# Modulation moved to the mixer's end, three feed-forward blocks opened at once, and sample units alternated with the last prompt group

### Which function is being tuned?

```python
def hybrid_layer(x, c, past_k, past_v, s0, dn_buf, ffn_buf, ...weights):
    mod = (jax.nn.silu(c) @ w_ada + b_ada)[:, None, :]
    sh1, sc1, gt1, sh2, sc2, gt2 = jnp.split(mod, N_MOD, axis=-1)   # 6 x 1024
    h = rms_norm(x, g_attn_norm) * (1.0 + sc1) + sh1
    proj = h @ w_in                                   # 1024 -> 3592
    ...
    o_sb = rms_norm(sb_attention(q, k_all, v_all, sb_bias, q_offset), g_sb_out)   # 8 heads x 64
    qkv_c, new_dn_buf = causal_dwconv(qkv_dn, dn_buf, w_dn_conv)
    ...
    o_dn, s_new = gated_delta_rule(qd, kd, vd, beta, log_a, s0)                   # 4 heads x 128
    o_dn = rms_norm(o_dn, g_dn_out) * silu(z_gate)
    mixed = jnp.concatenate([o_sb, o_dn], axis=-1)
    x = x + gt1 * (mixed @ w_out)
    h2 = rms_norm(x, g_ffn_norm) * (1.0 + sc2) + sh2
    up, new_ffn_buf = causal_dwconv(h2 @ w_up, ffn_buf, w_ffn_conv)   # 1024 -> 5632, width 3
    u, gate = jnp.split(up, 2, axis=-1)
    x = x + gt2 * ((jax.nn.silu(gate) * u) @ w_down)                  # 2816 -> 1024
    return x, k, v, s_new, new_dn_buf, new_ffn_buf
# prompt: 4 x 4096 tokens, no cache; samples: 128 x 8 tokens, 2048 cached tokens each, in pages
```

### What does the change do?

- Mixer: the modulation's buffers leave the arena and lie over buffers of the projection, so `th_mod` waits for the last projection, convolution and gate; attention (`th_kv`) waits for the samples' delta state instead of for the modulation. The priorities of the threads and some modelled costs are new, and the gate buffer is declared free (`zf`) one step earlier.
- Feed-forward start: the rows of the halo are loaded by transfers issued in parallel and cleared by DVE instead of POOL; halo, first and second block run as three threads with buffers of their own; the weight loads become a thread in another order; POOL's transfers have a ring of 32 semaphores instead of 16.
- Feed-forward end: the sample group's units alternate with the last prompt group's. A sample unit's convolution copies its columns behind the saved two and uses two operations over all eight positions in place of four over parts; the activations are kept, and the sample's down-projection runs in one piece at the end.

```diff
-    def __init__(self, nc, n_dma_sems=16):
+    def __init__(self, nc, n_dma_sems={"sp": 16, "pool": 32}):
...
-            self.free[op.eng] = t0 + 0.1
+            self.free[op.eng] = t0 + (0.95 if op.eng == "pool" else 0.34)
...
         def th_mod():
-            yield need("sdn")
-            for t in mod_t:
-                t.alias(sdn_t)
+            yield need(("proj", NP - 1))
+            yield need(("conv", 3 * NP - 1))
+            yield need(("silu", 3 * NP - 1))
+            for ts_, olds in ((wm, [Cc[0], Ee]), (scE, [hT[0]]), (mbd + [mgv], [hT[1]]), ([mmt], [rec[0]])):
+                for t in ts_:
+                    t.alias(olds)
...
         def th_kv():
-            yield need("mod")
+            yield need("sdn")
             for t in kvr + ets + att + R:
-                t.alias(mod_t)
+                t.alias(sdn_t)
...
-        self.s.run([(th_conv(), 0.0), (th_w(), 0.2), (th_sload(), 0.0), (th_dng(), 0.0), (th_proj(), 0.0), (th_sfront(), -0.3), (th_dno(), 0.4), (th_x(), 0.8), (th_dnm(), 0.1), (th_norm(), 0.0), (th_mod(), 0.5), (th_halo(), 0.5), (th_a2(), 0.3), (th_a1(), 0.3), (th_kv(), -0.2), (th_sample(), 0.5), (th_dns(), 0.0), (th_silu(), 0.8)])
+        self.s.run([(th_conv(), 0.0), (th_w(), 0.3), (th_sload(), 0.3), (th_dno(), 0.4), (th_dng(), 0.2), (th_x(), 0.3), (th_proj(), 0.0), (th_halo(), 0.5), (th_dnm(), 0.3), (th_a2(), 0.3), (th_mod(), 0.4), (th_sample(), 0.5), (th_sfront(), -0.3), (th_dns(), 0.0), (th_silu(), 0.8), (th_norm(), 0.4), (th_kv(), -0.2), (th_a1(), 0.4)])
...
-            for u in range(11):
-                self.dma(self.wdn[u][:], wd[u], writes=[self.wdn[u]], queue="pool")
-                if u < 6:
-                    self.wload(u + 5)
...
+        bufs = [(xt, mixb, yt, ssq[0], rstd[0]), (cf[0], e2b, xr, ssq[1], rstd[1]), (cf[1], a2b, yo, ssq[2], rstd[2])]
+        x1, mb = cf[1], a2b
+        self.E("dve", "memset", [], [x1], x1[:], 0.0)
+        self.E("dve", "memset", [], [mb], mb[:], 0.0)
+        self.dma_par([(x1[2 * q_:2 * q_ + 2, :], i["xp"][(4 * q_ + 2) * 128 - 2:(4 * q_ + 2) * 128, :]) for q_ in range(c.NQ)], [], x1)
...
-            if k < 0:
-                self.E("pool", "memset", [], [x1], x1[:], 0.0)
-                self.E("pool", "memset", [], [mixb], mixb[:], 0.0)
-                for q_ in range(c.NQ):
-                    r0 = (4 * q_ + 2) * 128 - 2
-                    self.dma(x1[2 * q_:2 * q_ + 2, :], i["xp"][r0:r0 + 2, :], writes=[x1])
...
+        def thread_h():
+            yield from block_a(0, -1, h2T[1], 130, hsub[1][2], bufs[2])
+        def thread_k():
+            yield from block_a(3, 1, h2T[0], 130, hsub[0][2], bufs[1])
...
+        def thread_w():
+            for u in range(11):
+                if u < 6:
+                    self.wload(u + 5)
+                    yield
+                self.dma(self.wdn[u][:], wd[u], writes=[self.wdn[u]], queue="pool")
...
+        LAG = 4
+        seq = [(gr, u) for gr in range(NG - 1) for u in range(11)] + [(NG - 1, u) for u in range(LAG)]
+        for u in range(11 - LAG):
+            seq += [(NG, u), (NG - 1, u + LAG)]
+        seq += [(NG, u) for u in range(11 - LAG, 11)]
...
-                            for kk, o_, src, t_ in ((1, c3[:, :, 1:8], g3[:, :, 0:7], g), (0, c3[:, :, 2:8], g3[:, :, 0:6], g),
-                                                    (1, c3[:, :, 0:1], f3[:, :, 1:2], FH), (0, c3[:, :, 0:2], f3, FH)):
-                                self.E("dve", "scalar_tensor_tensor", [t_, self.wfc, Cs], [Cs], ...)
-                            self.E("dve", "tensor_copy", [g], [FH], out=f3, in_=g3[:, :, 6:8])
+                        self.E("pool", "tensor_copy", [FH], [X], out=X[:, :, 0:2], in_=f3)
+                        self.act(X[:, :, 2:10], s3(g[:, 0:128]), AF.Copy, [g], [X])
+                        self.act(Cs[:, q, 0:128], g[:, 0:128], AF.Copy, [g, self.wfc], [Cs], scale=self.wfc[:, 2, ch:ch + 1])
+                        self.give(g)
+                        for kk in (1, 0):
+                            self.E("dve", "scalar_tensor_tensor", [X, self.wfc, Cs], [Cs], out=c3, in0=X[:, :, kk:kk + 8], ...)
+                        self.E("pool", "tensor_copy", [X], [FH], out=f3, in_=X[:, :, 8:10])
```

More of the change, by code:

```diff
@@ L260, in emit @@
                     dma_sems[q] = [st.enter_context(nc.semaphore("d_%s_%d" % (q, i)))
-                                   for i in range(self.n_dma_sems)]
+                                   for i in range(self.n_dma_sems[q])]
             for e in self.ops:
@@ L401, in cost @@
         two = all(x.dtype != F32 for x in [out] + ins)
-        return 0.15 + n * (0.00056 if two else 0.00106)
+        return 0.16 + n * (0.00056 if two else 0.00112)
     def E(self, eng, meth, reads, writes, *a, **kw):
@@ L462, in fence @@
             d = [o for o in s.ops[q] if o.is_dma]
-            for o in d[-s.n_dma_sems:]:
+            for o in d[-s.n_dma_sems.get(q, 1):]:
                 f.add(o)
@@ L880, in prompt @@
         hb = ring(1, "hb", [128, D], BF16) * 2
-        hT = ring(2, "hT", [128, DC, 259], BF16)
+        HR = sb("HR", [128, 2 * DC * 259], BF16)
+        hT = [Tile(HR[:, k * 2072:(k + 1) * 2072].rearrange("p (a b) -> p a b", a=DC), "hT") for k in range(2)]
         sm = ring(2, "sm", [128, 16], F32)
@@ L1360, in prompt @@
         sdn_t = [S8[1], S8b, vnm, KQ]
[L1361 to L1365, removed]
+        ceb = CE[:].bitcast(BF16)
+        h0f = HR[:, 0:2072]
+        wm = [Tile(ceb[:, k * 2048:(k + 1) * 2048], "wm") for k in range(2)]
+        scE = [Tile(h0f[:, k * 1024:(k + 1) * 1024], "scE") for k in range(2)]
+        h1w = HR[:, 2072:4120].bitcast(F32)
+        mbd = [Tile(h1w[:, k * 256:(k + 1) * 256], "mbd") for k in range(2)]
+        mgv = Tile(h1w[:, 512:768], "mgv")
+        mmt = Tile(rec[0][:].rearrange("p a b -> p (a b)")[:, 0:1024].bitcast(F32), "mmt")
         tabs = Tile(of[:], "tabs")
@@ L2037, in block_a @@
             yield
-            g = yield from self.take()
+            g = yield from self.take(mixb)
             tb = g[:, :].bitcast(BF16)
@@ L2046, in block_a @@
             for n in range(2):
-                g = yield from self.take()
+                g = yield from self.take(ht)
                 for dc in range(DC):
-                    self.mm(g[:, :], mT[:, dc, :], self.wout[:, dc, n * 512:(n + 1) * 512], dc == 0, dc == DC - 1, [H, self.wout], [g])
+                    self.mm(g[:, :], mT[:, dc, :], self.wout[:, dc, n * 512:(n + 1) * 512], dc == 0, dc == DC - 1, [ht, self.wout], [g])
                 yield
@@ L2070, in block_a @@
                 yield
-            g = yield from self.take()
+            g = yield from self.take(hb)
             tb = g[:, :].bitcast(BF16)
@@ L2075, in block_a, with thread_a @@
             yield
[L2076 to L2081, removed]
+            t3 = tb.rearrange("p (a b) -> p a b", a=DC)
+            if k >= 0:
+                self.act(mT, t3, AF.Copy, [g], [ht])
+            else:
+                self.act(hal[:], t3[:, :, 0:2 * c.NQ], AF.Copy, [g], [hal])
+                self.act(hal[:, :, 0:2], t3[:, :, 0:2], AF.Copy, [g, self.bvd], [hal], scale=self.bvd[:, 1:2])
             self.give(g)
             yield
+        def thread_h():
+            yield from block_a(0, -1, h2T[1], 130, hsub[1][2], bufs[2])
+            post("hal")
+            yield
+        def thread_k():
+            yield from block_a(3, 1, h2T[0], 130, hsub[0][2], bufs[1])
+            post("k1")
+            yield
+        def thread_a():
             for gr in range(NG):
-                H = h2T[gr % 2]
+                H, hs = h2T[gr % 2], hsub[gr % 2]
                 if gr >= 2:
                     yield need(("up", gr - 2))
-                self.E("dve", "tensor_copy", [hal], [H], out=H[:, :, 0:2], in_=hal[:, :, 2 * gr:2 * gr + 2])
+                yield from block_a(4 * gr + 2, 2 * gr, H, 2, hs[1], bufs[0])
+                yield need("hal")
+                self.E("dve", "tensor_copy", [hal], [hs[0]], out=H[:, :, 0:2], in_=hal[:, :, 2 * gr:2 * gr + 2])
                 yield
[L2090 to L2095, removed]
+                if gr == 0:
+                    yield need("k1")
+                else:
+                    yield from block_a(4 * gr + 3, 2 * gr + 1, H, 130, hs[2], bufs[0])
                 post(("h2T", gr))
@@ L2099, in thread_a @@
             yield need(("up", NG - 2))
[L2100 to L2103, removed]
+            yield from block_a(0, c.NOUT, h2T[NG % 2], 2, hsub[NG % 2][1], bufs[0])
             post(("h2T", NG))
             yield
+        wd = i["w_down"].rearrange("(u q p) n -> u p q n", p=128, q=2)
+        def thread_w():
+            for u in range(11):
+                if u < 6:
+                    self.wload(u + 5)
+                    yield
+                self.dma(self.wdn[u][:], wd[u], writes=[self.wdn[u]], queue="pool")
+                yield
+        LAG = 4
[3 more added lines that the diff above has]
+        seq += [(NG, u) for u in range(11 - LAG, 11)]
```

(107 more changed lines are left out.)

83 lines of the change are left out of this document (31 added, 52 removed).

### What did one profiled run look like?

How to read it: one execution, slowest core, us unless ns; L and a number is a source line. 1 busy time by engine, 2 the same in 40 slices (tenths; PEclk the granted TensorE clock), 3 DMA queues, 4 the chain that set the end, 5 groups by cost and what they waited for, 6 DMA issues and landing times.

```text
span 3621.5 us, 71782 instructions; the slowest of 8 cores (3578.1 to 3621.5 us)
## 1 busy us (share of the span) xinstructions
PE 2695.5 (74%) x23179; PEld 1947.5 (54%) x23179; DVE 2116.5 (58%) x4552; ACT 2065.8 (57%) x3650; POOL 968.5 (27%) x844
## 2 busy tenths in 40 slices
PE   2356787887888888888898887666622788888874
PEld 1144566666666666666676666444411555555542
DVE  3467566666666676666766565333310566676675
ACT  0233334764775777787777785677811555555532
POOL 1233333232233232322232223111121233333310
PEclk9577999998999999999999999887855899999996
DMA  9213655223222232223232329555676111111100
GB/s 173 56 42 94 110 116 114 53 67 74 59 79 55 69 80 64 76 61 75 61 72 61 78 74 141 119 133 123 133 124 105 47 54 53 65 65 62 65 31 20
DMA packets 201444, 289.81 MB, mean 80 GB/s; under 512 B 32048, under 2 KB 147588, under 8 KB 201079
## 3 DMA queue, kind: packets, MB, share of 16 engines
q0 software_dynamic: 67184, 106.46, 19.1%
q1 hardware_dynamic: 133895, 178.77, 16.2%
HBM read 337.01 MB, written 54.60 MB: 108 GB/s over the span
## 4 chain that ended last, share of the span: by engine, by line
PE 45%; DVE 19%; ACT 13%; issue 12%; DMA 7%; POOL 3%; DVEq 1%; SPq 1%; ACTq 0%; POOLq 0%
PE pt L411 19%; PE po L411 13%; PE z L411 10%; ACT AR L418 5%; DVE C L407 5%; DVE Cc L407 3%; PE pt L415 2%; DVE sc L407 2%; DVE AR L407 2%; ACT Fc L418 1%; ACT C L418 1%; DMA xt<-xp 1%; DVE PTn L407 1%; PE po L415 1%; DVE MT L407 1%
## 5 line engine op out<-in xcount | busy, mean ns | idle before, releaser
L418 ACT ACTIVATE AR<-z 128x1024 bf16<-128x1024 f32 (+1 forms) x576 | 564.8, 995 | 153.1 <-PE z L411 84.9
L411 PE MATMUL z<-AR,cbf 128*128 128x512 bf16 (+1 forms) x1120 | 313.7, 400 | 51.7 <-ACT AR L418 34.8
L418 ACT ACTIVATE AR<-AR 128x1024 bf16<-128x1024 bf16 (+3 forms) x299 | 304.7, 1019 | 19.4 <-DVE AR L407 3.8
L407 DVE TENSOR_TENSOR AR<-AR 128x1024 bf16<-128x1024 bf16 x256 | 204.9, 800 | 83.1 <-ACT AR L418 69.1
L407 DVE SCALAR_TENSOR_TENSOR C<-pt,wfc,C 128x256 f32<-128x256 f32 (+2 forms) x394 | 183.0, 466 | 104.0 <-ACT C L418 81.9
L407 DVE SCALAR_TENSOR_TENSOR C<-po,wfc,C 128x256 f32<-128x256 f32 (+2 forms) x398 | 182.8, 462 | 80.7 <-ACT C L418 58.9
L407 DVE SCALAR_TENSOR_TENSOR Cc<-pt,wdc,Cc 128x256 f32<-128x256 f32 (+1 forms) x366 | 166.5, 455 | 93.0 <-ACT Cc L418 73.1
L407 POOL TENSOR_TENSOR E<-E,C 128x512 f32<-128x512 f32 (+1 forms) x99 | 119.5, 1207 | 355.1 <-DVE C L407 302.5
L1859 POOL DMA_INDIRECT SK<-cache_k,s_idx x64 | 68.2, 1066 | 530.6 <-PE z L411 281.2
L411 PE MATMUL z<-wdn,A 128*128 128x512 bf16 x748 | 194.5, 406 | 15.3 <-DVE A L407 11.9
L411 PE MATMUL po<-AR 128*128 128x64 bf16 (+1 forms) x2368 | 137.0, 204 | 78.7 <-ACT AR L418 39.1
(11 more groups left out here) (513 smaller groups left out, 6789.8 us busy)
## 6 DMA issues: line engine op xcount, KB each, us to landing
AR<-krec SPq DMA_DIRECT2D x288, 192.0 KB
xt<-xp SPq DMA_DIRECT2D x48, 512.0 KB
krec<-rec SPq DMA_DIRECT2D x32, 384.0 KB
xt<-krec SPq DMA_DIRECT2D x30, 384.0 KB
x1d<-xt SPq DMA_DIRECT2D x17, 512.0 KB
xr<-x1d SPq DMA_DIRECT2D x34, 256.0 KB
AR<-w_ada POOLq DMA_DIRECT2D x16, 512.0 KB, 9.7
yp<-yo SPq DMA_DIRECT2D x32, 256.0 KB
```

Source lines behind the costliest of these rows:

```text
L407: return self.s.add(eng, lambda e: getattr(e, meth)(*a, **kw), reads, writes, occ=self.cost(eng, out, ins))
L411: return self.s.add("pe", lambda e: e.matmul(out, lhsT=lhsT, rhs=rhs, start=start, stop=stop, skip_group_check=skip), reads, writes, occ=n ...
L418: return self.s.add("act", lambda e: e.activation(out=out, in_=in_, func=func, **kw), reads, writes, occ=self.cost("act", out, [in_]))
```

### How long did it take before?

| | before |
|---|---|
| median time | 3619.68 us |
| profiled execution | 3623.06 us |
| its span, slowest core (others 3578.1 to 3616.3) | 3621.5 us |
| busy over the span | PE 74%, DVE 58%, ACT 57%, POOL 27% |
| 400 to 560 us: busy PE, ACT (sum of four 40 us windows) | 126.85, 58.45 us |
| 2280 to 2480 us: busy PE, ACT (two 100 us windows) | 133.41, 145.85 us |
| 2680 to 2760 us: busy PE; DMA share | 6.27 us; 1.19 and 1.10 |
| 2840 to 2880 us: busy PE, DVE | 34.81, 27.32 us |
| 3540 to 3580 us: busy PE, DVE | 24.40, 28.25 us |

### Did it help?

The kernel now needs 4.5% less time.

The changed kernel takes 3458.57 us (median of 4 runs, 3449.34 to 3502.03) against 3620.89 us before: a ratio of 0.9546, 95% interval 0.9519 to 0.9572, so 4.5% faster, 162 us. The ratio leaves out executions in which half of the chip ran at a lower clock; the medians include them. The forecast was 3440 us, 3365 to 3530.

The account below looks back on a forecast made before the run. The prediction took waits at three places, not one full engine, as the bound. Feed-forward start 95, its end 50 and mixer 40 us sum to 185, so 3435 us; it predicted 3440 us, range 3365 to 3530.

Parts of the forecast that it names:

- Mixer, forecast 40 us: Mixer: attention starts some 200 us earlier, about 24 units worth up to 95 us; busy PE and returning modulation leave 40.
- The forecast's strongest way to the other side: Mixer: attention displaces the projection, mixer ends 200 us later, all gains eaten, about 3635 us; chance of slower 0.03.
- Feed-forward start, forecast 95 us: Feed-forward start: only one block's chain, some 25 us, stays behind loads; first up-projection after 50 us instead of 145.
- Feed-forward end, forecast 50 us: Feed-forward end: VectorE loses about half its small operations, samples run beside the last group, output tail of 30 us stays.
- the samples run beside the last group: Feed-forward end: the samples' remaining work runs beside the last prompt group, where PE stays nearly full; part of 50 us.

### Why was the prediction right, and which of its steps were not?

The time fell by 162 us, to 3458.57 us, inside the forecast range. The main cause is in the mixer, 97 us, and takes two parts of the change together: attention's earlier start and the new thread priorities. With nothing but the delta rule's two priorities put back, the mixer ended at 2683 instead of 2558 us and this whole gain was gone. The second cause is the feed-forward's start, 72 us.

That the sum came so near (185 us forecast, 162 measured) is partly luck: the mixer gave 57 us more than its term, the feed-forward's start 23 us less, its end 39 us less, and 17 us were lost where no term stood.

In what follows the tail is the time from the projection's last block to the mixer's end; what is left over there are units of prompt attention and steps of the samples' attention over the cache.

- **Mixer, forecast 40 us, measured 97 us; the mechanism was wrong.** The step was that attention may start some 200 us earlier and that about 24 units done early are worth 95 us, of which TensorE's being busy there and the modulation's return take 55. The early start alone lost 37 us: with the modulation moved and the old order the mixer ended at 2692 instead of 2655 us and the kernel took 3682.60 us, although 16 fewer units were left over. The modulation's time does not vanish. With equal left-over work, 99 units and 26 cache steps, the tail was 547 us without the modulation in it (the kernel before) and 628 us with it (the changed kernel with the delta rule's old priorities): some 80 us. (The two differ in more than the modulation, so this size is argued; that the early start alone loses is measured.)
- **What pays for it is the order.** The new order alone brought the mixer's end 48 us forward, and with the early start 97 us. With the delta rule's two threads set 0.2 modelled us later in the list, 82 units and 18 steps are left over instead of 99 and 26, and the tail falls by 121 us, from 628 to 507 us. Taking the left-over cache steps away in both cases left 74 us of this: so 47 us go with eight more steps and 74 us with 17 more units. The projection also ends 60 us earlier, but only with both parts of the change: 2111 us with the new order alone, 2118 us with the modulation moved alone, 2051 us with both. Put together, from the kernel before: the projection's end -60, the tail from 547 to 628 us +81 and to 507 us -121, in all -100 us; the mixer's end itself moved by -97 us.
- **The count of left-over work is not the whole of it.** It explains that pair, which differs in two priorities only. With the modulation moved and the old order, 83 units and 23 steps are left and the tail is 575 us; with the whole change but all old priorities, 80 and 24, and 586 us. At the pair's prices (4.4 us a unit, 5.9 us a step) the two tails would be some 34 and 53 us shorter. What the trace shows is the order inside the tail: with the modulation moved alone the last cache step is issued 24 us after attention's last load, with all old priorities 87 us after it, in the changed kernel 38 us before it (core 2), so that the two run side by side to the end. The granted clock differs too (0.90 of full speed over the changed kernel's tail, 0.83 over both of these, core 2). How much of the difference goes with either, no run shows.
- **That work done early is cheap** fits TensorE's busy time, but is argued, not shown: beside the projection it was busy 83 to 87% of the time (1800 to 2100 us, core 2 of five of these kernels), in the tail 68 to 73% (2200 to 2500 us), and with the early start alone 16 units more were done before the projection's end, which came only 7 us later.
- **The forecast's strongest way to the other side did not happen.** It was that the new order lets attention displace the projection by 200 us. No variant ended the projection more than 7 us later than before.
- **Feed-forward start, forecast 95 us, measured 72 us; mechanism right, size off.** Parallel halo loads, clearing on VectorE and three blocks at once took the mixer's end to the first up-projection from 145 to 73 us, not to 50. The three were not run apart. The term overlooked was the loads of the samples' saved state: their transposes stand among the first blocks' in TensorE's order, and TensorE waits 26.7 us for them, at a DMA share of 1.17. The input of the halo's product is ready 6 us before TensorE gets to it behind such a wait, and the last input of the first up-projection's block 9 us. So 9 to 15 of the 23 us are an estimate from the trace for these loads; no run without them was made.
- **Feed-forward end, forecast 50 us, measured 11 us; the step that failed is that the samples run beside the last group.** With the samples' units put behind the last group again, everything else kept, the kernel took 3465.23 us instead of 3458.57 us, and the stage from the 25th output store to the end 194 instead of 198 us. With the alternation 22 units take about as long as 11 and then 11 take without it: TensorE was taken to stay nearly full there, but in the mixed stretch no engine is full (PE 46.04, DVE 37.72, ACT 30.52 of 60 us from 3320 to 3380 us). The alternation also lines up the last group's state stores with the samples' through one staging buffer: three buffers took 12 us off this stage (185.5 us), which the whole time (3464.79 us) is too coarse to show. What remains with them is the samples' last units, which are not done when the first eleven stores are. Without the alternation the stage is 15 us shorter than before the change (194 against 209 us); the samples' shorter convolution, their down-projection in one piece and the phase's new order are in that together.
- **Lost, not forecast: 17 us** while the groups run. The new order of the mixer, modelled costs and semaphore ring alone, with the feed-forward's text as before, made six groups take 508 instead of 500 us (509 in the changed kernel). The other 8 us, in the first group, did not come with them (92 us as before) and stay open.

Left open: which of the other priorities lets the projection end 60 us earlier once the modulation is out of its way. With all old priorities it ends at 2096 us, with the delta rule's two alone put back at 2055, so those two are not it.

### What carries over to other kernels?

Work moved off a busy stretch into a tail is not hidden by being moved: count what is left when the main loop ends, see which kind of it ends last, and price it at the tail's pace. In a fixed order made by a list scheduler a freed start and a changed order can be worth +37 and -48 us alone and -97 us together, so judge them in one table with both alone. Alternating two kinds of units gained nothing here, where neither filled an engine; look for an idle engine and a full one before counting the covered time. And a change at one stage is judged by that stage's own marks: 12 us were plain there and lost in the whole time.

### What did the runs show of the hardware?

The same product of 128x256 columns took 417 ns in median over 224 of the modulation's products with the modulation moved alone, and 273 ns in the changed kernel. Sorted by the clock granted while they ran, these products took the same in both kernels: 273 ns in median at the upper level, 421 ns at the lower. At the lower level ran 143 of the 242 that lie wholly in one level in the first, and 22 of 252 in the second (core 2). The granted clock around them, as a share of full speed, modulation moved alone and then changed:

```profile
2300.00:2400.00 100.00, 63.21 (x623) 41.78 (x632) 28.10 (x70) 51.98 (x72) 15.22 (x15) 0.76 0.74 141
```

```profile
2300.00:2400.00 100.00, 65.31 (x710) 44.80 (x718) 37.27 (x86) 64.80 (x93) 15.65 (x16) 0.86 0.90 161
```

In these two windows each stretch is granted 2.4 or 1.2 GHz, so a mean of 0.76 has more of the lower level than 0.86. TensorE was busy about as long in both, 63.21 and 65.31 us, but held 623 products in the one and 710 in the other: among sparser work the modulation was dearer by itself too.
